# The first norm of a two-layer trunk: four chunks on the un-normalised stream, and new orders for the first splits and transfers

**Trace summary.** One profiled execution on the slowest core, in us unless ns is written; L12 is line 12 of the kernel. 1 busy time (PEld: TensorE's weight loads), 2 busy tenths in 40 slices (PEclk: granted clock), 3 DMA queues, 4 the chain that ended last, 5 costly groups with the idle time before them and its releaser, 6 DMA issues.

```text
span 2035.9 us, 33445 instructions
## 1 busy us (share of the span) xinstructions
PE 2010.7 (99%) x12871; PEld 1830.6 (90%) x12871; DVE 1640.0 (81%) x1672; ACT 1304.4 (64%) x1168; POOL 9.2 (0%) x65
## 2 busy tenths in 40 slices
PE   8999999999999999999999999999999999999997
PEld 8999999999999999999988888888888888888886
DVE  5998967565558988776588888988889888898887
ACT  7666555453346566554567777777777777777776
POOL 0000000000000000000000000000000000000000
PEclk9999999999999999999999999999999999999999
DMA  7545545455555545564389899999999989999895
GB/s 243 186 130 187 167 165 187 145 181 189 184 166 166 184 133 167 189 195 156 134 315 380 323 370 365 339 376 325 370 344 359 376 324 374 335 356 384 321 380 186
DMA packets 309915, 527.22 MB, mean 259 GB/s; under 512 B 13598, under 2 KB 156598, under 8 KB 309814
## 3 DMA queue, kind: packets, MB, share of 16 engines
q1 hardware_dynamic: 309814, 525.81, 73.8%
HBM read 524.73 MB, written 1.05 MB: 258 GB/s over the span
## 4 chain that ended last, share of the span: by engine, by line
PE 83%; DVE 9%; ACT 4%; issue 4%; DMA 0%; DVEq 0%; SPq 0%; POOL 0%; ACTq 0%
PE ps L1699 25%; PE ps L1701 25%; PE ps L1700 25%; DVE w_lo L1092 4%; ACT w_hi L690 1%; DVE c L1159 1%; PE ps L2073 1%; ACT w_hi L697 1%; PE ps L2148 1%; PE ps L1852 1%; PE ps L1872 1%; PE ps L1818 0%; DMA raw<-in_w_in 0%; PE ps L2137 0%; PE ps L2136 0%
## 5 line engine op out<-in xcount | busy, mean ns | idle before, releaser
L1092 DVE TENSOR_TENSOR w_lo<-raw,w_hi 128x2048 fp32r<-128x2048 f32 (+1 forms) x330 | 752.1, 2280 | 228.9 <-ACT w_hi L690 163.9
L1699 PE MATMUL ps<-w_hi,a_hi 128*128 128x512 f32 (+1 forms) x1472 | 565.9, 384 | 0.0
L1701 PE MATMUL ps<-w_hi,a_lo 128*128 128x512 f32 (+1 forms) x1472 | 560.5, 381 | 0.0
L1700 PE MATMUL ps<-w_lo,a_hi 128*128 128x512 f32 (+1 forms) x1472 | 559.6, 380 | 0.0
L1699 PE MATMUL ps<-a_hi,w_hi 128*128 128x256 f32 x1456 | 416.3, 286 | 3.8 <-DVE w_lo L1092 2.4
L1700 PE MATMUL ps<-a_lo,w_hi 128*128 128x256 f32 x1456 | 411.9, 283 | 0.0
L1701 PE MATMUL ps<-a_hi,w_lo 128*128 128x256 f32 x1456 | 411.9, 283 | 0.0
L697 ACT ACTIVATE w_hi<-raw 128x2048 fp32r<-128x2048 f32 x171 | 328.1, 1919 | 122.3 <-PE ps L1701 122.3
L690 ACT ACTIVATE w_hi<-raw 128x2048 fp32r<-128x2048 f32 (+1 forms) x159 | 300.5, 1895 | 88.5 <-PE ps L1701 84.6
L1701 PEld LDWEIGHTS ps<-w_hi,a_lo 128*128 128x128 f32 x1472 | 276.5, 188 | 53.7
L1700 PEld LDWEIGHTS ps<-w_lo,a_hi 128*128 128x128 f32 x1472 | 276.8, 188 | 50.7
(11 more groups left out here) (320 smaller groups left out, 2127.0 us busy)
## 6 DMA issues: line engine op xcount, KB each, us to landing
raw<-in_moe_w SPq DMA_DIRECT2D x171, 1024.0 KB, 6.0
raw<-in_w_in SPq DMA_DIRECT2D x68, 1024.0 KB, 5.2
mem_t<-in_moe_w SPq DMA_DIRECT2D x56, 1024.0 KB, 5.5
area<-in_moe_w SPq DMA_DIRECT2D x56, 1024.0 KB, 5.5
xf<-in_moe_w SPq DMA_DIRECT2D x56, 1024.0 KB, 5.3
raw<-in_ffn_w SPq DMA_DIRECT2D x33, 1024.0 KB, 5.2
raw<-in_w_mlstm_out SPq DMA_DIRECT2D x8, 1024.0 KB, 5.0
raw<-in_w_out SPq DMA_DIRECT2D x8, 1024.0 KB, 5.8
```

What stands on the lines that cost most here:

```text
L1092: return dve.tensor_tensor(dst, whole, as_f32(hi), ALU.subtract)
L1699: pe.matmul(dst, wh, xh, start=start, stop=False, skip_group_check=True)
L1700: pe.matmul(dst, wh, xl, start=False, stop=False, skip_group_check=True)
L1701: return pe.matmul(dst, wl, xh, start=False, stop=stop, skip_group_check=True)
```

**Old kernel.**

| what | value |
|---|---|
| time, median of 3 (lowest to highest) | 2037.68 us (2036.8 to 2040.47) |
| profiled execution, own time / span | 2037.62 us / 2035.9 us |
| TensorE (PE) busy over the span | 2010.7 us (99%) |
| VectorE (DVE) busy | 1640.0 us (81%) |
| ScalarE (ACT) busy | 1304.4 us (64%) |
| PE busy in 0 to 16 us | 7.34 us |
| PE busy in 16 to 100 us | 83.97 us |
| DVE busy in 60 to 80 us | 19.30 us |

**Task.**

```python
T, D, DEPTH = 256, 1024, 2
mem_n = rms_norm(mem, mem_norm_g)
h = x
for l in range(DEPTH):
    h = h + hybrid_mixer(rms_norm(h, norm_mix_g[l]), ...)
    h = h + memory_cross_attention(rms_norm(h, norm_xattn_g[l]), mem_n, ...)
    hn = rms_norm(h, norm_ffn_g[l])
    h = h + (swiglu if l % 2 == 0 else moe_swiglu)(hn, ...)
out = rms_norm(h, final_norm_g)

def hybrid_mixer(xn, w_in, b_in, ...):
    proj = xn @ w_in + b_in              # columns: c_a, c_b, p_u, m_q, m_k, m_v, m_z, m_i, m_f, gates
    u = c_a * sigmoid(c_b)               # c_a and c_b: 512 columns each, four chunks together
    u = causal_depthwise_conv(u, 31 taps)
    ...
# rms_norm(h, g) = h * g / sqrt(mean(h * h) + eps), with one factor per token
```

**Modification.** Layer 0 takes the way of layer 1 for chunks 0 to 3: the turned stream `h` times the gain is split into `b_hi` and `b_lo`, the squares are summed by the ones-matmul inside chunk 1, and the factor is applied as the chunks leave PSUM. The norm into `a_hi`, `a_lo` is then done before the split of chunk 4. Chunk 0 is split in two halves. The parameters are turned after chunk 1 instead of chunk 0, the loads of chunks 3 and 4 are issued ahead of `mem`, and the three steps that prepare `mem` move from chunks 0, 1, 3 to chunks 3, 4, 5.

```diff
-MEM_STEPS = (0, 1, 3)
+MEM_STEPS = (3, 4, 5)
...
             params(0)
+            load(0, RAW, chunk_source(0, RAW))
+            late_params(0)
+            load(0, RAW + 1, chunk_source(0, RAW + 1))
             sp.dma_start(mem_tok, w["mem"][0].rearrange("(t p) d -> p t d", p=P)).then_inc(mem_in, 16)
...
+            def first_pairs():                                   # ScalarE
+
+                def hi(j):
+                    act.wait_ge(h_ff.sem, j + 1)
+                    for k in (2 * j, 2 * j + 1):
+                        ins = act.activation(b_hi[:, k, :], h[:, k, :], ACT.Copy, scale=g_first[:, k:k + 1])
+                    ins.then_inc(glu_hi.sem, 1)
                 act.wait_ge(g_c, 1)
+                hi(0)
+                hi(1)
+                act.wait_ge(landed[0], 16)
+                act.activation(w_hi[0][:, 0:CH // 2], raw[0][:, 0:CH // 2], ACT.Copy).then_inc(act_once, 1)
+                act.activation(w_hi[0][:, CH // 2:CH], raw[0][:, CH // 2:CH], ACT.Copy).then_inc(hi_done.sem, 1)
+                hi(2)
+                hi(3)
+                split(0, 1)
+                for j in range(4):
+                    square(0, 0, j)
+                split(0, 2)
...
             def mixer(layer):                                    # ScalarE
                 if layer == 0:
-                    first_norm()
+                    first_pairs()
+                split(layer, SPL)
+                std(layer, 0)
+                act.wait_ge(par_c.sem, par_c.at(layer, 1))
+                first(layer, 0)
+                later(layer, 0)
+                norm_hi(layer, 0, a_hi)
...
-            def first_norm():
+            def first_pairs():                                   # VectorE
+
+                def low(j):
+                    dve.wait_ge(glu_hi.sem, j + 1)
+                    for k in (2 * j, 2 * j + 1):
+                        ins = dve.scalar_tensor_tensor(b_lo[:, k, :], h[:, k, :], g_first[:, k:k + 1], as_f32(b_hi[:, k, :]), ALU.mult, ALU.subtract)
+                    ins.then_inc(glu_lo.sem, 1)
+                stream(0)
...
+                stream(1)
                 dve.wait_ge(g_c, 1)
+                low(0)
+                stream(2)
+                dve.wait_ge(act_once, 1)
+                lo(w_lo[0][:, 0:CH // 2], raw[0][:, 0:CH // 2], w_hi[0][:, 0:CH // 2]).then_inc(dve_once, 1)
+                low(1)
+                dve.wait_ge(hi_done.sem, hi_done.at(0, 1))
+                lo(w_lo[0][:, CH // 2:CH], raw[0][:, CH // 2:CH], w_hi[0][:, CH // 2:CH]).then_inc(lo_done.sem, 1)
+                low(2)
+                stream(3)
+                low(3)
+                split(0, 1)
+                for j in range(1, 4):
+                    add_squares(0, 0, j)
+                split(0, 2)
 
             def mixer(layer):                                    # VectorE
                 if layer == 0:
-                    first_norm()
+                    first_pairs()
                     params(0, 7)
+                split(layer, SPL)
+                factor(layer, 0)
+                first(layer, 0)
+                later(layer, 0)
+                norm(layer, 0, R_NORM, a_hi, a_lo)
                 dve.wait_ge(wif_split.sem, wif_split.at(layer, 1))
                 lo(wif_lo[:, :, :], wif[:, :, :], wif_hi[:, :, :]).then_inc(wif_split.sem, 1)
-                for c in range(SPL + layer, N_MIX + SPL):
+                for c in range(SPL + 1, N_MIX + SPL):
                     first(layer, c - SPL)
                     if c < N_MIX:
                         split(layer, c, chunk_len(c))
...
                 for k in range(blocks):                          # TensorE, project
+                    if layer == 0 and c == 0 and k == blocks // 2:
+                        pe.wait_ge(lo_done.sem, lo_done.at(0, 1))
+                    if layer == 0 and c == 1 and k == blocks - 2:
+                        sum_added(0, 0)
...
-                    if layer == 0 and c == 0:
+                    if layer == 0 and c == 1:
                         pe.wait_ge(h_ff.sem, 4)
                         params(0, 7)
                     if layer == 0 and c == MEM_STEPS[-1]:
                         pe.wait_ge(m_scaled, TT)
                         pe.wait_ge(par_c.sem, 1)
+                        pe.wait_ge(std_done.sem, std_done.at(0, 1))
+                        pe.wait_ge(if_dve.sem, 1)
                         turn_pairs(mem_tok, 4, pair_t)
```

More of the change, by code:

```diff
@@ L268, in trunk @@
         take = iter(range(0, 1144, 8))
-        x_tok, mem_tok, xn_tok = (t[:, :, :].rearrange("p (t k) n -> p t (k n)", t=TT) for t in (q_t, k_t, xf))
-        junk = (flat2(cacc), flat2(c31))
+        x_tok, mem_tok = (t[:, :, :].rearrange("p (t k) n -> p t (k n)", t=TT) for t in (q_t, k_t))
+        junk = [flat2(mem_t)[:, t * D:(t + 1) * D] for t in range(TT)]
         g_rows, g_first = wdk[0:KB, 0, 0:P], rstd[:, 0, 0:KB]
-        x_stat, m_stat = ([small[:, f + 2 * i:f + 2 * i + 2] for i in range(3)] for f in (48, 54))
+        m_stat = [small[:, 54 + 2 * i:54 + 2 * i + 2] for i in range(3)]
         f_stat = [small[:, f:f + n] for f, n in ((52, 4), (56, 2), (58, 2), (60, 2))]
@@ L314, in trunk @@
         g_t, g_c = sem("first_gain_turned"), sem("first_gain_copied")
-        x_ss, tok_std, x_scaled, pair_t = sem("x_squared"), sem("token_std"), sem("x_scaled"), sem("pairs_turned")
+        act_once, tok_std, dve_once, pair_t = sem("scalar_entry_steps"), sem("token_std"), sem("vector_entry_steps"), sem("pairs_turned")
         tok_t = sem("stream_turned")
@@ L321, in trunk @@
         squared = sig("squared", 12)
-        sq_add = sig("squares_added", 2)
+        sq_add = sig("squares_added", 3)
         summed = sig("squares_summed", 12)
@@ L405, in trunk @@
         ff_bank = sem("ff_bank_summed")
-        glu_hi, glu_lo = sig("glu_in_hi", 4, before=-4), sig("glu_in_lo", 4, before=-4)
-        glu_scaled = sig("glu_scaled", 2, before=-2)
+        glu_hi, glu_lo = sig("glu_in_hi", 4), sig("glu_in_lo", 4)
+        glu_scaled = sig("glu_scaled", 2)
         def esig(name, per_block, before=0):
@@ L499, in params, with late_params @@
                 sp.dma_start(prow[R_MEMG:R_MEMG + 8, 2, :], w["mem_norm_g"].rearrange("(r p) -> r p", p=P)).then_inc(par_in.sem, 16)
+            def late_params(layer):
                 sp.dma_start(vb_pool[:, :], at_layer(w["b_in"], layer)[:, C_V:C_V + D].broadcast_to([P, D])).then_inc(vb_in.sem, 16)
@@ L517, in _ @@
             params(0)
+            load(0, RAW, chunk_source(0, RAW))
+            late_params(0)
+            load(0, RAW + 1, chunk_source(0, RAW + 1))
             sp.dma_start(mem_tok, w["mem"][0].rearrange("(t p) d -> p t d", p=P)).then_inc(mem_in, 16)
             for layer in range(DEPTH):
-                for c in range(0 if layer else RAW, N_MIX):
+                for c in range(0 if layer else RAW + 2, N_MIX):
                     load(layer, c, chunk_source(layer, c))
@@ L533, in _ @@
                     params(layer + 1)
+                    late_params(layer + 1)
                     for j in range(N_FF):
@@ L670, in in_slots @@
         def in_slots(layer, n):
-            return n == 1 or (n == 2 and layer == 0)
+            return layer == 0 or n == 1
         def as_f32(a):
@@ L807, in first @@
                 elif kind == "cb":
[L808 to L816, removed]
+                    act.wait_ge(glu_scaled.sem, glu_scaled.at(layer, i + 1))
+                    for n in range(2):
+                        ins = act.activation(sgb[:, n, :], sgb[:, n, :], ACT.Sigmoid, bias=col(0, C_B // P + 2 * i + n))
+                    ins.then_inc(b_sig.sem, 1)
                 elif kind == "pu":
@@ L910, in ahead @@
                     e_split(0, m)
-            def first_norm():
[L914 to L919, removed]
-                act.wait_ge(g_c, 1)
[L921 to L930, removed]
+            def first_pairs():
[4 more added lines that the diff above has]
+                    ins.then_inc(glu_hi.sem, 1)
+                act.wait_ge(g_c, 1)
+                hi(0)
[9 more added lines that the diff above has]
+                split(0, 2)
             def mem_std():
@@ L934, in mem_std @@
                 for t in range(TT):
-                    act.activation(junk[t], mem_tok[:, t, :], ACT.Square, accum_out=m_stat[0][:, t:t + 1]).then_inc(x_ss, 1)
-                act.wait_ge(x_ss, 2 * TT)
+                    act.activation(junk[t], mem_tok[:, t, :], ACT.Square, accum_out=m_stat[0][:, t:t + 1]).then_inc(act_once, 1)
+                act.wait_ge(act_once, 1 + TT)
                 act.activation(m_stat[1], m_stat[0], ACT.Sqrt, bias=eps[:, 0:1], scale=1.0 / D).then_inc(tok_std, 1)
             def mem_scale():
-                act.wait_ge(x_scaled, TT + 1)
+                act.wait_ge(dve_once, 2)
                 for t in range(TT):
@@ L945, in mem_copy @@
                 for i in range(4):
-                    act.wait_ge(pair_t, KB // 2 + i + 1)
```

(62 more changed lines are left out.)

**Effect.** Slower: a run takes 0.82% more time than it did.

The changed kernel takes 2054.95 us (median of 4, 2053.68 to 2056.2) against 2038.31 us before (median of 4, 2036.8 to 2040.47). The ratio is 1.0082, with a 95% interval of 1.0069 to 1.0094: 16.6 us slower. The profiled execution took 2056.2 us, and its span is 2054.4 us. It lies 18.5 us over the span of before, so the profile shows about 2 us more than the medians do.

The account below looks back on a forecast made before the run. TensorE was taken to bound the kernel almost everywhere, idling only before chunk 0. The sum was 2037.7 + 3.6 (stall at chunk 4) + 0.3 (moved mem turn) = 2041.6 us, range 2038.5 to 2043.8 us.

Parts of the forecast that it names:

- Chunk 0 starts about 2.9 us earlier: Before chunk 0, where TensorE idles: half a ScalarE copy and half a VectorE subtraction let it start near 13.1, not 16.02 us.
- That the early start is not kept: At chunk 1: VectorE ends its subtraction at about 21.6 us, leaving 0.6 us, which the parameter turn behind chunk 1 takes back.
- VectorE reaches chunk 4's weights at 43.4 us and stalls TensorE for 3.6 us: Before chunk 4: VectorE's list of 15.4 us from 28.0 us ends at 43.4 us; TensorE is through chunk 3 at 39.7 us.
- the other terms: VectorE's list up to chunk 4: 0.6 copies, 2.3 chunk 3, 1.75 reciprocal, 0.7, 0.45 gate weights, 1.5, 2.3 us.
- The norm was priced from layer 1: Norm in VectorE's list before chunk 4: 5.8 us, taken from 620.78 to 626.55 us in layer 1.
- The moved mem turn waits another 0.3 us for the gate rows: Behind chunk 5: the moved turn waits for gate rows on a still late VectorE, costing another 0.3 us or so.
- VectorE's lag shrinks afterwards: After chunk 4's stall: VectorE's lists fit into the chunks, so its lag shrinks; no size given.

**Why the prediction was wrong.**

The forecast was 2041.6 us, 3.9 us slower, with 2043.8 us as the upper bound; measured were 2054.95 us, 16.6 us slower. The direction was right and the place of the first wait too, but the size was missed by a factor of four.

**The main cause.** Two waits of TensorE in layer 0's first chunks, each followed by a stretch at half clock, make up the loss: 7.3 us before the transposes that turn mem, with 2.3 us of slow instructions behind it, and 5.1 us before chunk 4, with 1.6 us of slow matmuls. That is 16.3 us, and 16.3 us is the lag at the first broadcast of the running maximum, in chunk 11 (90.9 us before, 107.2 us after). Changes of order alone removed nearly all of it. With three of them (mem scaled ahead of ScalarE's gate-row steps, chunk 4's split ahead of the norm on both engines, the mem turn one chunk later) the kernel took 2043.05 us, beside 2038.67 us for the kernel before in the same round. With ScalarE's copy of chunk 5's weights also ahead of the second sigmoid it took 2040.01 us beside 2037.7 us, and its lag at the first maximum broadcast was 0.6 us. So some 14 of the 16.6 us hung on the order of the lists of ScalarE and VectorE. The additional operations and the new order of the transfers stayed in all these kernels, so by themselves they cost at most the 2.3 us that are left; neither was taken back alone.

**Chunk 0 starts about 2.9 us earlier: right.** It started at 13.21 instead of 16.02 us.

**That the early start is not kept: right.** Chunk 1 started at 21.56 us (21.6 us forecast), against 22.27 us before, since VectorE ended its low part then. That lead of 0.7 us was gone when TensorE ended chunk 3, at 39.83 us; before, it began the mem turn there at 39.81 us. TensorE also ran the first 21 matmuls at 0.213 us instead of 0.12 us, which the forecast left out, but that cost nothing. With filler transposes ahead of chunk 0 it ran at full clock and chunk 1 still started at 21.49 us.

**VectorE reaches chunk 4's weights at 43.4 us and stalls TensorE for 3.6 us: right mechanism, too small.** VectorE ended them at about 44.85 us, and the wait was 5.08 us. (The forecast's own times, 43.4 and 39.7 us, differ by 3.7 us.) Of the 1.4 us by which VectorE was later than forecast, 0.3 us was there when it began to copy the parameters (28.32 instead of 28.0 us), and 1.26 us is idle time inside the norm; the other terms came out some 0.1 us shorter. The norm was priced from layer 1, where it does not wait; here ScalarE loaded the sigmoid's table, 1.28 us at 33.74 us, only once the scaled result had come, and its first high part of the norm was late by that much. The clock behind the wait, another 1.6 us, was in no term.

**The moved mem turn waits another 0.3 us for the gate rows: this is the step that failed.** The forecast followed the turn's wait for VectorE and left out its other wait, for ScalarE's scaled mem. The scaling stood in ScalarE's list behind gate-row steps that themselves wait for VectorE. VectorE's bias rows ended at 62.2 us, the three steps with two table loads took until 66.1 us and the scalings until 68.2 us, so TensorE waited 7.3 us. With the scaling alone moved ahead of those steps the wait was 0.87 us and the time 2047.61 us. The Trainium skill, "PSUM — Partial Sum Buffer", section "Engine vs sequencer instructions", says that the queues of ScalarE and VectorE are strictly first in, first out; the trace agrees, as ScalarE stood idle for 6.03 us with a scaling behind the waiting step whose input was there for the last 3 us of it.

**VectorE's lag shrinks afterwards: wrong up to the gate rows.** It was 6.8 us at chunk 4's low part (42.57 instead of 35.80 us) and 7.4 us at the gate rows (61.25 instead of 53.83 us). VectorE stood idle for 2.77 us at 45 to 48 us. It scales chunk 2's result, ScalarE takes the sigmoid, and only then copies chunk 5's weights, which VectorE needs next. Before the change ScalarE read that sigmoid's input from PSUM itself. This hand-over is a part of why chunk 4's split moved alone brought nothing (2054.57 us): VectorE still reached the gate rows only 1.0 us earlier, and the wait before the turn grew to 11.7 us. Taking the hand-over out, on top of the three changes of order, let VectorE reach the gate rows and TensorE the first maximum broadcast 3.0 us earlier; the distance in time to the kernel before fell by 2.1 us, from 4.4 to 2.3 us.

**What stays open.** The kernel with all four changes of order is 0.6 us behind at the first maximum broadcast but 2.3 us slower in time (ratio 1.0002 to 1.0021). In the stretch of 60 us around 1030 us, where the tokens are routed, its granted clock is 0.89 against 0.94 before. From layer 1's second norm to the end the profiled executions took 1121.1 us before, 1123.2 us in the changed kernel, 1121.2 us with the mem scaling moved alone, 1121.5 us with chunk 4's split moved alone, 1123.0 us with three changes of order, 1123.1 us with the filler transposes added to those, and 1124.3 us with all four changes of order. These kernels do the same work there, and the times follow no order of the edits, so a part of the 2.3 us may be chance of the execution; with one profiled execution of each this was not settled.

**What to carry to other kernels.**

When work moves to another place in an engine's list, write down for each consumer all the producers it waits for, and for each producer what stands directly ahead of it in its own list and what that waits for. A helper's operation of 2 us behind a step that waits for another engine holds the consumer for the whole of that wait. If two waits of the bounding engine are fed by one late engine, removing the first alone only lengthens the second; shorten or reorder the late engine's list up to the last of them. And price an idle stretch of TensorE with the half-clock stretch behind it: 5.1 us of wait cost 6.7 us here, and 7.3 us cost 9.6 us, while no slow stretch followed the waits of 0.99 and 1.06 us in the kernel with three changes of order.

**What the runs showed of the hardware that was not expected.**

The slow matmuls at the start are not always seen in the granted clock. In the changed kernel the matmuls from 13.2 to 17.6 us followed each other at 0.213 us, while the granted clock of these slices is 1.00:

```profile
15.00:16.00 1.00, 1.00 (x7) 1.00 (x6) 1.00 (x4) 0.00 (x0) 0.00 (x0) 1.00 0.29 65
```

In the kernel with all four changes of order the same chunk began at 0.12 us, went over to 0.213 us at 14.07 us and came back at 17.5 us, and there the slices show it:

```profile
15.00:16.00 1.00, 1.00 (x7) 1.00 (x7) 1.00 (x4) 0.00 (x0) 0.00 (x0) 0.50 0.40 103
```

The Trainium skill, "TensorE: Matmul & The Clock Gate", section "Seeing it yourself", warns that the clock events of a trace have been unreliable. The first of these two traces agrees; the distance between matmuls was the safer sign.

The load of a function table on ScalarE (1.28 us) can hide or not. In the changed kernel the sigmoid's load starts at 33.74 us, when the sigmoid's input is there, and the step ahead of it in ScalarE's list is a square root. In the kernel with three changes of order, where the copy of chunk 4's weights stands ahead of it, it starts as that copy ends, 5.0 us ahead of the sigmoid, and VectorE's 1.26 us of idle time in the norm is gone:

```profile
31.11 1.28 ACT L816 ACT_TABLE_LOAD   x1
36.09 0.91 ACT L816 ACTIVATE sgb<-sgb,par 128x256 f32<-128x256 f32 x2 [3.70 <-DVE sgb L1263]
```

Which property of the step ahead decides this was not tested.
